# One inference step of a sparse-attention / linear-attention / PEER layer: all experts by matrix products in place of gathered expert rows

## The chip, the cores and the metric

The kernel runs on one core of a Trainium2 chip. A core has a matrix engine (TensorE, PE in the profile, with its weight loads as PEld), a vector engine (VectorE, DVE), a scalar engine (ScalarE, ACT), GpSimd (POOL), a sync engine that issues transfers (SP), and 16 DMA engines between device memory (HBM) and the on-chip memory. Products of PE go to a second on-chip memory, PSUM, of eight banks of 128 x 512 float32. Every tensor here is float32. The metric is device microseconds of one execution; the time of a kernel is the median of its runs.

## The reference

The layer works on 1024 prompt tokens and 32 sample tokens, 1056 in all, of width 1024. It has a gated linear attention, a sparse attention, a merge with a layer norm (its result is `h1`), and then the part that this change is about, PEER: each token retrieves 16 of 16384 one-neuron experts for each of 8 heads.

```python
q = (h @ w_pq).reshape(n, P_HEADS, 2, P_HALF)
s1 = jnp.einsum('nhd,hkd->nhk', q[:, :, 0], pk1)      # 128 scores of the first half key
s2 = jnp.einsum('nhd,hkd->nhk', q[:, :, 1], pk2)      # 128 scores of the second half key
v1, i1 = lax.top_k(s1, 16); v2, i2 = lax.top_k(s2, 16)
cand = v1[..., :, None] + v2[..., None, :]            # 256 sums for each head
sc, j = lax.top_k(cand, 16)
e = take_along_axis(i1*128 + i2, j)                   # 16 of 16384 experts for each head
g = softmax(sc)
a = gelu(einsum('nhkd,nd->nhk', pu[e], h))
out = einsum('nhk,nhkd->nd', g * a, pv[e])
h2 = layer_norm(alpha*h + out)
```

`pu` and `pv` are 16384 x 1024 each (67.1 MB). A token needs 128 rows of each of them.

## The kernel before, in words

`streaming_step` runs five parts one after the other, each in a block of its own that all engines leave together: `gated_linear`, `project_attention`, `sparse_attention`, `merge`, and `run_experts`. Only the last is changed. Tokens are cut into 9 tiles, eight of 128 and one of 32 (`ROWS`).

`run_experts` holds `h1` (tokens on partitions) and `h1T` (width on partitions). Its work is a list of 66 turns, one for each head of each tile (the sample tile takes two). `turns` writes the order out once and every engine walks it. In a turn:

- **POOL** (`turn`, L1328) copies 16 expert numbers for each of 128 tokens, then issues for each of the 16 picks one indirect transfer that fetches 128 rows of `pu`, one for each token (L1351), into a ring of 8 tiles `u_rows`, and one of `pv` for the turn before (L1357) into `v_rows`.
- **DVE** (L1614) multiplies each `u_rows` tile with `h1` and sums it to one dot product a token. When 16 are there, ACT makes the gelu (L1471) and DVE multiplies with the softmax weight (L1621).
- **ACT** (L1461) scales the identity by a column of those weights, so that `diag` has one weight for each token on its diagonal.
- **PE** (L1412) multiplies `diag` with the `v_rows` tile into PSUM `acc` (two products of 128 x 512 for each pick). The first product of a tile adds alpha times `h1` (L1407).
- At the end of a tile DVE takes `acc` out (L1634), runs `layer_norm` (L979 to L995), and SP stores the tile.

Between the rows the same engines also do the picking: PE multiplies `h1T` with 16 blocks of `w_pq` (L1379) for three groups of tiles (256, 512 and 288 tokens) and the result with the half keys (L1387), ACT copies both out of PSUM (L1440, L1447), and DVE runs `top16` (L1504 to L1511), `candidates` (50 sums of each head are enough) and the one-hot lookups of the expert numbers (L1596 to L1602).

`merge` comes just before and is the same in both kernels. Its products of 352 tokens (L1054) and of 512 columns (L1075) and its transposes of 128 x 128 (L1066) are read below.

Of the kernel before, what the change touches and what calls it, by code (L numbers as in the profile page):

```python
# [1128 lines left out]

def run_experts(nc, io, res, sem):  # L1130
# [7 lines left out]
    RING = 8  # L1138
    DG = 4
    MAIN = TILES - 1  # L1140
    GROUPS = [[0, 1], [2, 3, 4, 5], [6, 7, 8]]
    NB = 2 * PH
    NS = PH * PK * TS // P
    with ExitStack() as ctx:
        def sb(name, shape, dt=F32):
            return ctx.enter_context(nc.sbuf_tensor(name, shape, dt))
        wq = sb("w_pq_sb", [P, 2, KD, P])
        pk = sb("pk_sb", [P, NB, P])
        qT = sb("pqT", [P, 2, 4 * P])
        kw = sb("key_scores", [P, 2, 4, P])  # L1150
        v = sb("key_top", [P, 4, NB, PK])
        iu = sb("key_at", [P, 4, NB, PK], U32)
# [6 lines left out]
        ef = sb("expert_f", [P, PH, PK])  # L1159
        hot = sb("one_hot", [P, PK, NCAND])  # L1160
        iota = sb("iota_sb", [P, NCAND])
        tot = sb("total", [P, PH])
        smp_e = sb("sample_expert", [TS, PH * PK], U32)
        smp_w = sb("sample_weight", [TS, PH * PK])
        U = sb("u_rows", [P, RING, D])
        V = sb("v_rows", [P, RING, D])
        atu = sb("u_rows_at", [P, 2, PK], U32)
        atv = sb("v_rows_at", [P, 2, PK], U32)
        dots = sb("dots", [P, 2, PK])
        gl = sb("gelu", [P, PK])  # L1170
        wt = sb("expert_w", [P, 2, PK])
        dg = sb("diag", [P, DG, P])
        zero = sb("zero", [P, P])
        ai = sb("alpha_ident", [P, P])

        fold = sb("fold", [P, 2, TS])
        y = sb("y", [P, D])
        gain, offset = sb("ln2_g_sb", [P, D]), sb("ln2_b_sb", [P, D])
        st, mv = sb("ln2_st", [P, 12]), sb("ln2_mv", [P, 2])
        acc = ctx.enter_context(nc.psum_tensor("acc", [P, D], F32))  # L1180
        pq = ctx.enter_context(nc.psum_tensor("pq_ps", [P, 2, 512], F32))
        pss = ctx.enter_context(nc.psum_tensor("key_ps", [P, 2, 512], F32))
        ident, h1, h1T = res["ident"], res["h1"], res["h1T"]
        expert, weight = sb("expert", [P, TILES, PH * PK], U32), sb("weight", [P, TILES, PH * PK])
        experts = expert[:].rearrange("p t k -> p (t k)")
        weights = weight[:].rearrange("p t k -> p (t k)")
        u_in = [sem(f"u_in{j}") for j in range(RING)]
        v_in = [sem(f"v_in{j}") for j in range(RING)]
        wq_in = [sem("w_pq_in0"), sem("w_pq_in1")]
        (pk_in, ln_in, q_ready, q_copied, s_ready, s_copied, top_done, step, hot_step, hot_done, e_asked, e_given, picked,  # L1190
         at_set, pool_seen, dve_seen, dot_done, gelu_done, w_done, diag_done, v_used, sum_done, acc_read, y_step, y_ready, y_out,
         root_asked, root_given, const_set, spread) = (sem(n) for n in (
            "pk_in", "ln2_in", "pq_ready", "pq_copied", "key_ready", "key_copied", "top_done", "pick_step", "hot_step", "hot_done",
            "exp_asked", "exp_given", "picked", "at_set", "pool_seen", "dve_seen", "dot_done", "gelu_done", "w_done", "diag_done",
            "v_used", "sum_done", "acc_read", "y_step", "y_ready", "y_out", "root2_asked", "root2_given", "const_set", "spread"))

        head_picked = sem("head_picked")

        def group_tokens(g):
            a = GROUPS[g][0] * P  # L1200
            return a, a + sum(ROWS[t] for t in GROUPS[g])

        def queries(g):
            return [("query", g, b) for b in range(NB + 1)]

        def pick(t):  # L1210
            return [("pick", t, part) for part in range(PH + 2)]

        def spaced(items, n):
            return [items[len(items) * i // n:len(items) * (i + 1) // n] for i in range(n)]

        def extras(t):

            q1, q2 = queries(1), queries(2)
            steps = {0: pick(1)[0:1] + spread_over(pick(1)[1:], q1[0:8]), 1: q1[8:] + pick(2),
                     4: spread_over(pick(5), q2[0:8]), 5: q2[8:] + pick(6), SAMPLE: []}  # L1220
            if t == 0:

                return [pick(0)[2:]] + spaced(steps[0], PH - 1)
            return spaced(steps[t], PH if t < SAMPLE else 2) if t in steps else None

        def spread_over(one, two):

            at = [((i + 0.5) / len(x), k, x[i]) for k, x in enumerate((one, two)) for i in range(len(x))]
            return [step for _, _, step in sorted(at, key=lambda v: v[:2])]

        def after_rows(steps):

            rows = [[] for _ in range(PK)]
            for i, s in enumerate(steps):
                rows[(i + 1) * PK // (len(steps) + 1) - 1].append(s)
            return rows
        ALONE = after_rows([])

        def turns(eng, side, turn, boundary):


            for s in queries(0) + pick(0)[0:2]:
                side(s)
            for t in range(TILES):
                ex = extras(t)
                if ex is not None:
                    for h, steps in enumerate(ex):
                        turn(t * PH + h, h % 2, t, h, after_rows(steps))
                        close_turn(eng, t * PH + h, h % 2)
                        if h == 0 and t:  # L1250
                            boundary(t - 1)
                    continue

                beside = {0: (0,), 1: (1, 2), 6: (7, 8, 9), 7: ()}
                for h in (0, 1, 6, 7):
                    if h == 6:
                        with eng.Fori(0, (PH - 4) // 2) as pair:
                            for x in range(2):
                                n = pair * 2 + (t * PH + 2 + x)
                                turn(n, x, t, None, ALONE)  # L1260
                                side(("pick", t + 1, pair * 2 + (3 + x)))
                                close_turn(eng, n, x)
                    turn(t * PH + h, h % 2, t, h, ALONE)
                    for part in beside[h]:
                        side(("pick", t + 1, part))
                    close_turn(eng, t * PH + h, h % 2)
                    if h == 0:
                        boundary(t - 1)

            turn(MAIN * PH + 2, 0, None, 0, ALONE)  # L1270
            boundary(SAMPLE)

        closers = {}

        def close_turn(eng, n, b):
            if eng in closers:
                closers[eng](n, b)

        def rows_of(t):
            return ROWS[t]  # L1280

        with nc.Block() as block:
            @block.sync
            def _(sp):
                wv = io["w_pq"].rearrange("(k p) n -> p k n", p=P)

                def load(i):
                    if i >= 2:

                        sp.wait_ge(q_ready, i - 1)  # L1290
                    b = i % NB
                    sp.dma_start(wq[:, i % 2, :, :], wv[:, :, b * P:(b + 1) * P]).then_inc(wq_in[i % 2], 16)
                load(0)
                sp.dma_start(pk[:], io["pkT"]).then_inc(pk_in, 16)
                sp.dma_start(iota[:], io["iota"]).then_inc(pk_in, 16)
                load(1)
                for i in range(2, NB):
                    load(i)
                sp.dma_start(gain[:], io["ln2_g"].to_broadcast([P, D])).then_inc(ln_in, 16)
                sp.dma_start(offset[:], io["ln2_b"].to_broadcast([P, D])).then_inc(ln_in, 16)  # L1300
                for i in range(NB, 2 * NB):
                    load(i)

                def store(t):
                    sp.wait_ge(y_ready, t + 1)
                    dst = io["y_p"][t * P:(t + 1) * P, :] if t < SAMPLE else io["y_s"]
                    sp.dma_start(dst, y[0:ROWS[t], :]).then_inc(y_out, 16)
                store(0)
                store(1)
                store(2)  # L1310

                load(2 * NB)
                load(2 * NB + 1)
                store(3)
                for i in range(2 * NB + 2, 3 * NB):
                    load(i)
                for t in range(4, TILES):
                    store(t)
                sp.wait_ge(y_out, 16 * TILES)

            @block.gpsimd
            def _(pool):
                def hold(n):

                    if not isinstance(n, int):
                        pool.sem_inc(pool_seen, 1)
# [409 lines left out]
```

## Time and profile before

| | us |
|---|---|
| three runs | 4888.28, 4855.87, 4891.03 |
| median | 4888.28 |
| span of the profiled execution | 4854.9 |
| the run nearest to that span | 4855.87 |

The span is from the first to the last instruction of the profiled execution; the time of a run holds what lies around it too, about 1 us by the nearest run. In rows of the profile, PE and PEld are apart. A float32 matrix product shows as two MATMUL records and two LDWEIGHTS records, so counts of PE rows are halved to get products; a transpose shows as one of each. The duration of a PE row holds the drain of its last record, so a price is better read from the start of one row to the start of the next. "Idle before" is the time that the engine stood idle just ahead of the group, with what ended it.

### The profile page before, as it was taken

How to read it: one execution, taken by the hardware profiler on the slowest of the kernel's cores; microseconds unless marked ns; L12 is line 12 of the kernel's file. 1: busy time of each engine (PE TensorE's matmuls, PEld its weight loads, DVE VectorE, ACT ScalarE, POOL GpSimd, SP SyncE). 2: the span in 40 equal slices, each digit the busy share in tenths (PEclk: the TensorE clock that was granted, in tenths of full speed). 3: DMA queues.
4: the chain of work that ended last, by engine and by line, in shares of the span. 5: the costliest groups of instructions: out<-in, count | busy, mean ns of one | idle time of the engine just before them, and what ended most of it. 6: DMA issues, size and time to landing. Idle time of an engine off the chain costs nothing.

```text
span 4854.9 us, 35025 instructions
## 1 busy us (share of the span) xinstructions
PE 3808.4 (78%) x10196; PEld 1735.7 (36%) x10196; DVE 2587.8 (53%) x5932; ACT 821.8 (17%) x1886; POOL 2443.7 (50%) x2256
## 2 busy tenths in 40 slices
PE   9899898878999667888676667677778667667677
PEld 4444445545664523333222222223234222222222
DVE  0323239997214675666565465465556656445453
ACT  1210123332100111111111111111111111111111
POOL 0000000000000077777777777777777777777776
PEclk9889989987799889999999999999999999999999
DMA  2100100000210499999999999999999999999998
GB/s 82 36 2 2 55 19 20 14 7 1 70 35 27 128 340 347 354 333 332 355 364 363 366 367 360 367 372 362 362 364 388 352 355 355 359 359 353 352 368 320
DMA packets 405562, 1185.00 MB, mean 244 GB/s; under 512 B 39936, under 2 KB 125248, under 8 KB 405264
## 3 DMA queue, kind: packets, MB, share of 16 engines
q0 software_dynamic: 304384, 1107.96, 61.2%
q1 hardware_dynamic: 101008, 74.99, 5.1%
q8 instruction: 81, 1.33, 0.1%
q14 instruction: 89, 0.73, 0.0%
HBM read 1176.60 MB, written 6.20 MB: 244 GB/s over the span
## 4 chain that ended last, share of the span: by engine, by line
POOL 20%; DMA 17%; PE 15%; issue 9%; DVE 5%; ACT 1%; POOLq 0%; DVEq 0%; SPq 0%; ACTq 0%
DMA v_rows<-in_pv,v_rows_at 14%; PE acc L1412 11%; POOL u_rows L1351 10%; POOL v_rows L1357 9%; PE pq_ps L1379 4%; DMA u_rows<-in_pu,u_rows_at 2%; DVE u_rows L1614 1%; PE key_ps L1387 0%; DVE key_at L1507 0%; DVE one_hot L1600 0%; ACT diag L1461 0%; DVE one_hot L1596 0%; DVE key_top L1504 0%; DVE top_at L1507 0%; DVE expert_f L1602 0%
## 5 line engine op out<-in xcount | busy, mean ns | idle before, releaser
L1412 PE MATMUL acc<-v_rows,diag 128*128 128x512 f32 (+1 forms) x4224 | 2064.5, 623 | 840.6 <-DMA v_rows<-in_pv,v_rows_at 587.5
L1614 DVE CUSTOM_DVE_ANT_0 u_rows<-u_rows,late 128x1024 f32<-128x1024 f32 x1056 | 1274.2, 1226 | 1061.5 <-DMA u_rows<-in_pu,u_rows_at 1054.7
L1412 PEld LDWEIGHTS acc<-v_rows,diag 128*128 128x128 f32 (+1 forms) x4224 | 751.2, 192 | 2135.1 <-issue 1261.4
L1357 POOL DMA_INDIRECT v_rows<-in_pv,v_rows_at x1056 | 1225.1, 1160 | 325.3 <-issue 235.8
L1351 POOL DMA_INDIRECT u_rows<-in_pu,u_rows_at x1056 | 1179.8, 1117 | 369.9 <-issue 291.3
L1461 ACT ACTIVATE diag<-ident_sb,expert_w 128x128 f32<-128x128 f32 x1024 | 379.7, 397 | 1451.4 <-PE acc L1412 1364.6
L1338 POOL COPY u_rows_at<-expert 128x16 uint32<-128x16 uint32 (+1 forms) x66 | 20.2, 306 | 1193.2 <-DVE expert L1605 1180.8
L1379 PE MATMUL pq_ps<-xT_sb,w_pq_sb 128*128 128x256 f32 (+2 forms) x768 | 238.8, 465 | 8.2 <-DMA iota_sb<-in_iota 7.6
L306 POOL DMA_DIRECT2D out_gla_p<-gla_S x4 | 2.3, 587 | 480.9 <-DVE gla_S L630 480.9
L1504 DVE MAX8 key_top<-key_scores 128x8 f32<-128x128 f32 (+1 forms) x288 | 68.1, 283 | 271.2 <-ACT key_scores L1447 171.3
L930 DVE MAX8 m<-score 128x8 f32<-128x384 f32 (+6 forms) x209 | 183.4, 878 | 5.3
L744 PE MATMUL att_pg<-xT_sb,w_b 128*128 128x352 f32 x384 | 155.7, 571 | 34.9 <-DVE mT L968 34.9
L1379 PEld LDWEIGHTS pq_ps<-xT_sb,w_pq_sb 128*128 128x128 f32 x768 | 147.0, 193 | 97.2 <-issue 77.7
L932 DVE MATCH_REPLACE8 score<-m,score 128x384 f32<-128x384 f32 (+6 forms) x209 | 179.9, 861 | 0.0
L335 PE MATMUL gla_pp<-xT_sb,w_gk 128*128 128x352 f32 x384 | 163.3, 538 | 3.9 <-ACT late L458 3.6
L155 PE MATMUL zps<-w_dsa,xT_sb 128*128 128x512 f32 (+3 forms) x432 | 142.8, 491 | 8.4 <-DMA w_dsa<-in_w_in 8.4
L630 DVE SCALAR_TENSOR_TENSOR gla_S<-gla_S,dec,gla_pu 128x128 f32<-128x128 f32 x128 | 44.5, 348 | 171.7 <-PE gla_pu L403 168.3
L1075 PE MATMUL mg_pm<-w_out_sb,mT 128*128 128x512 f32 (+1 forms) x288 | 125.0, 593 | 1.7 <-DVE mT L1114 1.7
L744 PEld LDWEIGHTS att_pg<-xT_sb,w_b 128*128 128x128 f32 x384 | 90.4, 242 | 100.2 <-issue 76.6
L1054 PE MATMUL mg_pm<-xT_sb,w_merge 128*128 128x352 f32 x384 | 119.5, 465 | 5.6 <-DMA w_merge<-in_w_pa 5.6
L761 PE MATMUL att_ps<-kT,aqT 64*128 64x512 f32 (+3 forms) x192 | 98.0, 627 | 19.8 <-DVE mx L955 18.1
L1440 ACT COPY pqT<-pq_ps 128x256 f32<-128x256 f32 (+2 forms) x48 | 21.7, 452 | 525.0 <-PE pq_ps L1379 525.0
(207 smaller groups left out, 3045.9 us busy)
## 6 DMA issues: line engine op xcount, KB each, us to landing
w_pq_sb<-in_w_pq SPq DMA_DIRECT2D x48, 512.0 KB, 12.6
u_rows<-in_pu,u_rows_at POOLq DMA_INDIRECT x1056, 6.2
v_rows<-in_pv,v_rows_at POOLq DMA_INDIRECT x1056, 6.2
xT_sb<-in_xT SPq DMA_DIRECT2D x8, 528.0 KB, 7.0
w_gvr<-in_w_in SPq DMA_DIRECT2D x2, 2048.0 KB, 13.0
w_gk<-in_w_in SPq DMA_DIRECT2D x8, 512.0 KB, 6.1
w_dsa<-in_w_in SPq DMA_DIRECT2D x2, 2048.0 KB, 10.3
w_b<-in_w_in SPq DMA_DIRECT2D x8, 512.0 KB, 4.2
```

What stands on the lines that cost most here:

```text
L155: last = pe.matmul(zps[0:ROWS[t], t % 2, c * 512:c * 512 + b - a], xT[:, k, tok(t)], w[:, k, a:b], start=(k == 0), stop=(k == KD - 1))
L335: last = pe.matmul(pp[:, c, 0:b - a], wk[:, h % 2, part, kk, :], xT[:, kk, a:b], start=(kk == 0), stop=(kk == KD - 1))
L744: last = pe.matmul(pg[:, 0:b - a], wb[:, f % 2, lo + kk, :], rhs[:, kk, a:b], start=(kk == 0), stop=(kk == kn - 1))
L930: link.add(dve.max(m8[0:R, r % 2, :], s))
L932: link.add(dve.match_replace(s, m8[0:R, r % 2, :], s, GONE))
L1075: last = pe.matmul(pm[0:R, 2 * (t % 2) + c, :], mT[:, kk, tok(t)], wo[:, kk, c * 512:(c + 1) * 512], start=(kk == 0), stop=(kk == KD - 1))
L1351: pool.indirect_dma_start(out=U[:, j % RING, :], out_offset=None, in_=io["pu"], in_offset=bass.IndirectOffsetOnAxis(ap=atu[:, b, j:j + 1], ...
L1357: pool.indirect_dma_start(out=V[:, j % RING, :], out_offset=None, in_=io["pv"], in_offset=bass.IndirectOffsetOnAxis(ap=atv[:, b, j:j + 1], ...
L1379: last = pe.matmul(pq[:, i % 2, 0:e - a], wq[:, i % 2, kk, :], h1T[:, kk, a:e], start=(kk == 0), stop=(kk == KD - 1))
L1412: last = pe.matmul(acc[0:R, c * 512:(c + 1) * 512], dg[:, j % DG, 0:R], V[:, j % RING, c * 512:(c + 1) * 512], start=False, stop=False)
L1461: act.activation(dg[:, j % DG, 0:ROWS[tile]], src, ACT.Copy, scale=wt[:, 1 - b, j:j + 1]).then_inc(diag_done, 1)
L1614: dve.tensor_tensor_reduce(U[:, j % RING, :], U[:, j % RING, :], h1[:, t, :], 1.0, 0.0, ALU.mult, ALU.add, dots[:, b, j:j + 1]).then_inc(d ...
```

## The change

`run_experts` becomes two blocks, `expert_inputs` and `expert_outputs`, with two internal tensors in HBM between them (`act_spool` and `gate_spool`, 69 MB each). No row of `pu` or `pv` is gathered; both are read once, in blocks of 128 experts.

`expert_inputs` walks 128 blocks `b`. The 128 rows of `pu` are turned by eight transposes, copied out by ACT, and multiplied with `h1T` for all 1056 tokens in three column groups of 384, 384 and 288; ACT writes the gelu of each and SP stores the block. The first 16 blocks also carry the 16 query blocks of the picking, in the same column groups. From block 25 on each column group also carries a gate quad: for each of four tokens one product of two 128 x 128 one-hot matrices (picks on partitions, the number of the second half key scaled by the softmax weight, and the number of the first half key), which gives the token's weight for each of the 16384 experts; ACT copies it out, and SP stores 32 tokens at a time (2 MB).

```diff
+                turn(0)
+                for b in range(NBLK):
+                    if b + 1 < NBLK:
+                        turn(b + 1)
+                    pe.wait_ge(tp_taken, 2 * (b + 1))
+                    for cg in range(3):
+                        product(unit(b, cg), cg, puT[:, b % 2])
+                        if 1 <= b <= NB:
+                            scores(b - 1, cg)
+                        work = gate_work(b, cg)
+                        if work:
+                            if work[1] < 0:
+                                turn_picks(work[0])
+                            else:
+                                gate_quad(*work)
                     if b < NB:
...
+                        for cg in range(3):
+                            product(query_unit(b, cg), cg, wq[:, b % 2])
...
+                def product(n, cg, w):
+                    if n >= 3:
+                        pe.wait_ge(u_taken, n - 2)
+                    a, e = CG[cg]
+                    for k in range(KD):
+                        last = pe.matmul(ups[:, n % 3, 0:e - a], w[:, k, :], h1T[:, k, a:e], start=(k == 0), stop=(k == KD - 1))
...
+                    for x in range(4):
+                        y = r % 4 * 4 + x
+                        last = pe.matmul(gps[:, gq % 2, x * P:(x + 1) * P], oh2[:, gi % 2, y, :], oh1[:, gi % 2, y, :], start=True, stop=True)
```

DVE does the picking as before, now for all tiles at once, and makes the one-hot matrices 16 tokens at a time:

```diff
+                    dve.tensor_tensor(oh1[:, gi % 2], keys_f[:].unsqueeze(1).to_broadcast([P, 16, P]),
+                                      picksT[:, t % 2, 0, j * 16:j * 16 + 16].unsqueeze(2).to_broadcast([P, 16, P]), ALU.is_equal)
+                    for x in range(16):
+                        at = j * 16 + x
+                        last = dve.tensor_scalar(oh2[:, gi % 2, x, :], keys_f[:], picksT[:, t % 2, 1, at:at + 1], picksT[:, t % 2, 2, at:at + 1],
+                                                 ALU.is_equal, ALU.mult)
```

`expert_outputs` walks 32 steps of four blocks. SP loads the gates (pieces of 512 bytes), the activations and the rows of `pv`; DVE multiplies gates and activations (`weigh`); PE multiplies with `pv` for each of eight 128-wide slices of the output; DVE adds each PSUM tile to `acc`, which starts as alpha times `h1T`. In the last step the sums are transposed back, and `layer_norm` and the stores follow tile by tile.

```diff
+                    sp.dma_start(g[:, s % 2], gv[:, :, s * EB * 32:(s + 1) * EB * 32]).then_inc(g_in[s % 2], 16)
+                    if s >= 3:
+                        sp.wait_ge(v_ready, 24 * (s - 2))
+                    sp.dma_start(w[:, s % 3], av[:, s * EB:(s + 1) * EB, :]).then_inc(a_in[s % 3], 16)
+                    sp.dma_start(pv[:, s % 3], pvv[:, s * EB:(s + 1) * EB, :]).then_inc(pv_in[s % 3], 16)
...
+                    for d in range(KD):
+                        n = s * 24 + cg * KD + d
+                        if n >= BANKS:
+                            pe.wait_ge(v_taken, n - BANKS + 1)
+                        for c in range(EB):
+                            last = pe.matmul(vps[:, n % BANKS, 0:e - a], pv[:, s % 3, c, d * P:(d + 1) * P], w[:, s % 3, c, a:e],
+                                             start=(c == 0), stop=(c == EB - 1))
+                        last.then_inc(v_ready, 1)
...
+                    dve.tensor_tensor(x, x, g[:, s % 2].rearrange("p m (c t) -> p c m t", t=32), ALU.mult).then_inc(weighted, 1)
...
+                            ins = dve.tensor_tensor(acc[:, d, a:e], acc[:, d, a:e], vps[:, n % BANKS, 0:e - a], ALU.add)
```

Removed with the gathers are the `u_rows` and `v_rows` rings, the copies of expert numbers on POOL, the dot products of L1614, `diag` of L1461 and the products of L1412. POOL is left with two instructions at the start.

## Rows read from the trace of the kernel before

**Rows 1.** Page: span, busy us (share) xinstructions by engine, chain by engine.
```profile
span 4854.9 us, 35025 instructions
PE 3808.4 (78%) x10196; PEld 1735.7 (36%) x10196; DVE 2587.8 (53%) x5932; ACT 821.8 (17%) x1886; POOL 2443.7 (50%) x2256
...
POOL 20%; DMA 17%; PE 15%; issue 9%; DVE 5%; ACT 1%; POOLq 0%; DVEq 0%; SPq 0%; ACTq 0%
```

**Rows 2.** Windows, expert stage: us, busy (xcount) by engine, PEclk, DMA share, GB/s.
```profile
1593.00:4855.00 3262.00, 2370.75 (x5352) 950.45 (x5352) 1846.83 (x4463) 496.29 (x1290) 2438.92 (x2244) 0.96 0.94 350
```

**Rows 3.** Page, DMA queue of the gathers: packets, MB, share of 16 engines.
```profile
q0 software_dynamic: 304384, 1107.96, 61.2%
```

**Rows 4.** Page, groups: count | busy us, mean ns | idle before, releaser.
```profile
L1412 PE MATMUL acc<-v_rows,diag 128*128 128x512 f32 (+1 forms) x4224 | 2064.5, 623 | 840.6 <-DMA v_rows<-in_pv,v_rows_at 587.5
L1614 DVE CUSTOM_DVE_ANT_0 u_rows<-u_rows,late 128x1024 f32<-128x1024 f32 x1056 | 1274.2, 1226 | 1061.5 <-DMA u_rows<-in_pu,u_rows_at 1054.7
...
L1357 POOL DMA_INDIRECT v_rows<-in_pv,v_rows_at x1056 | 1225.1, 1160 | 325.3 <-issue 235.8
```

**Rows 5.** PE timeline in merge: start us, us, engine, line, shape, xrecords.
```profile
1288.36 4.90 PE L1054 MATMUL mg_pm<-xT_sb,w_merge 128*128 128x352 f32 x16
...
1295.46 4.90 PE L1054 MATMUL mg_pm<-xT_sb,w_merge 128*128 128x352 f32 x16
```

**Rows 6.** PE timeline, end of merge: 512-column products and transposes.
```profile
1496.54 13.90 PE L1075 MATMUL mg_pm<-w_out_sb,mT 128*128 128x512 f32 x32
1510.28 1.04 PE L1066 MATMUL mg_pm<-ident_sb,late 128*128 128x128 f32 x8
1511.15 13.90 PE L1075 MATMUL mg_pm<-w_out_sb,mT 128*128 128x512 f32 x32
```

**Rows 7.** PE timeline, start of the expert stage: queries and key scores.
```profile
1599.01 9.61 PE L1379 MATMUL pq_ps<-xT_sb,w_pq_sb 128*128 128x256 f32 x32 [7.58 <-DMA iota_sb<-in_iota]
...
1612.74 0.61 PE L1387 MATMUL key_ps<-pk_sb,pqT 128*128 128x128 f32 x4
1613.18 3.62 PE L1379 MATMUL pq_ps<-xT_sb,w_pq_sb 128*128 128x256 f32 x16
1616.64 0.61 PE L1387 MATMUL key_ps<-pk_sb,pqT 128*128 128x128 f32 x4
```

**Rows 8.** Windows over the queries, columns as in rows 2.
```profile
1613.18:1636.58 23.40, 23.40 (x122) 20.92 (x121) 17.03 (x96) 4.47 (x13) 0.00 (x0) 1.00 0.48 135
```

**Rows 9.** Sparse attention: windows, and one PE timeline row of transposes.
```profile
1171.00:1264.00 93.00, 91.16 (x334) 60.11 (x334) 39.39 (x91) 25.08 (x49) 0.00 (x0) 0.50 0.00 1
```
```profile
1190.80 1.92 PE L773 MATMUL att_pt<-ident_sb,probs 128*128 128x128 f32 x8
```

**Rows 10.** Groups of DVE and ACT, columns as in rows 4.
```profile
L1600 DVE TENSOR_TENSOR one_hot<-one_hot,cand_e 128x800 f32<-128x800 f32 (+1 forms) x69 | 68.3, 990 | 4.1 <-DVE one_hot L1596 0.2
...
L1440 ACT COPY pqT<-pq_ps 128x512 f32<-128x512 f32 (+1 forms) x32 | 15.7, 492 | 467.3 <-PE pq_ps L1379 467.3
...
L1521 DVE TENSOR_SCALAR key_at_f<-key_at_f 128x128 f32<-128x128 f32 (+1 forms) x8 | 1.8, 226 | 0.3
```
```profile
L1112 DVE TENSOR_TENSOR gated<-sig,mg_pm 128x352 f32<-128x352 f32 x24 | 12.5, 522 | 154.6 <-ACT sig L1088 154.6
```

**Rows 11.** DMA issues: count, KB each, us to landing; page, then 1595:1665 alone.
```profile
w_pq_sb<-in_w_pq SPq DMA_DIRECT2D x48, 512.0 KB, 12.6
...
w_gvr<-in_w_in SPq DMA_DIRECT2D x2, 2048.0 KB, 13.0
...
out_y_p<-y SPq DMA_DIRECT2D x8, 512.0 KB, 6.6
```
```profile
w_pq_sb<-in_w_pq SPq DMA_DIRECT2D x16, 512.0 KB, 4.0
```

**Rows 12.** DVE timeline: first and last instructions of a tile's layer norm.
```profile
1570.17 1.29 DVE L983 BATCH_NORM_STATS2 ln_st<-late 128x6 f32<-128x512 f32 x2
...
1574.47 1.22 DVE L995 TENSOR_TENSOR late<-late,ln_b_sb 128x1024 f32<-128x1024 f32 x1
```

More of the change, by code:

```diff
@@ L1197, in run_experts @@
[L1197 to L1271, printed above, removed]
@@ L1294, in _, with query_weights @@
+                def query_weights(q):
+                    sp.dma_start(wq[:, q % 2, :, :], wv[:, :, q * P:(q + 1) * P]).then_inc(wq_in[q % 2], 16)
+                rows(0)
+                rows(1)
+                query_weights(0)
                 sp.dma_start(pk[:], io["pkT"]).then_inc(pk_in, 16)
                 sp.dma_start(iota[:], io["iota"]).then_inc(pk_in, 16)
[L1296 to L1299, printed above, removed]
@@ L1313, in _ @@
[L1313 to L1319, printed above, removed]
+                rows(2)
+                query_weights(1)
+                stored = 0
+                for b in range(NBLK):
+                    if b + 3 < NBLK:
+                        sp.wait_ge(tp_ready, 2 * (b + 1))
+                        rows(b + 3)
+                    sp.wait_ge(u_taken, unit(b, 2) + 1)
+                    sp.dma_start(a_spool[b], act_st[:, b % 3, :]).then_inc(a_out[b % 3], 16)
+                    if b + 2 < NB:
+                        sp.wait_ge(u_ready, query_unit(b, 2) + 1)
+                        query_weights(b + 2)
+                    done = sum(1 for x in range(b + 1) for cg in range(3) if (gate_work(x, cg) or (0, -1))[1] >= 0)
+                    while stored < NT // 32 and 8 * (stored + 1) <= done:
+                        sp.wait_ge(g_taken, 8 * (stored + 1))
+                        sp.dma_start(g_spool[stored].rearrange("p (b t) -> p b t", t=32), gst[:, stored % 2]).then_inc(g_out[stored % 2], 16)
+                        stored += 1
@@ new lines, in scores @@
+                def scores(q, cg):
+                    act.wait_ge(s_ready, 3 * q + cg + 1)
+                    if q >= 2 and cg == 0:
+                        act.wait_ge(top_done, q - 1)
+                    sv = sps[:, 0:3 * P].rearrange("p (x k) -> p x k", k=P)
+                    full = [t for t in S3[cg] if ROWS[t] == P]
+                    last = act.copy(kw[:, q % 2, full[0]:full[-1] + 1, :], sv[:, 0:len(full), :])
+                    if len(full) < 3:
+                        last = act.copy(kw[0:TS, q % 2, SAMPLE, :], sv[0:TS, 2, :])
+                    last.then_inc(s_taken, 1)
```

621 lines of the change are left out of this document (320 added, 301 removed).

## The prediction

> **What bounds the kernel now.** I read the page's span, busy times and chain first. No engine is busy throughout: PE has 78% of the span, DVE 53%, POOL 50%, and the chain is spread over POOL, DMA, PE and issue [rows 1]. Such a chain says that something they share sets the pace. The window over the expert stage names it: from 1593 us to the end, 3262 us, two thirds of the kernel, the 16 DMA engines are 94% busy at 350 GB/s [rows 2]. The queue of the gathers moved 1108 MB [rows 3], which is 1056 tokens x 128 picks x 2 rows x 4 KB; at 350 GB/s that alone is 3166 us. The groups agree: DVE's dot products stand idle for 1062 us, 1055 of it for `u_rows`; PE's products with `v_rows` stand idle for 841 us, 588 of it for `v_rows`; POOL needs 1.16 us for each issue [rows 4]. So the stage is bound by gathered bytes, and the reader is to see that PE, its largest user of time, is not the bound there. What is bought by taking the bytes away is at most these 3262 us less the time of what comes instead.
>
> **What the change removes.** All of it: the gathered bytes, the issues, the dot products, `diag` and the products of L1412. The bytes that remain are 67 MB each of `pu` and `pv`, and 69 MB written and read back for each spool, 410 MB; at 350 GB/s that is 1.2 ms [rows 2], beside more than 4 ms of PE work below.
>
> **What it adds on PE.** The price of a column comes from dense stretches. In merge, 24 records (12 products of 352 columns) go from 1288.36 to 1295.46: 592 ns each, 1.681 ns a column [rows 5]. 32 records (16 products of 512) go from 1496.54 to 1510.28: 859 ns, 1.678 a column [rows 6]. In the queries, 8 products of 256 go from 1613.18 to 1616.64: 432 ns, 1.69 a column [rows 7]. The new products have 384 and 288 columns, between these; I take 1.68. All weight loads and waits are in these starts, so nothing is added for them.
>
> - One block of 128 experts: 8 products x 1056 columns x 1.68 = 14.19 us. `expert_inputs` has 128 blocks: 1817 us. Sixteen query blocks of the same size: 227 us.
> - `expert_outputs`: 32 steps x 8 slices x 4 blocks x 1056 columns is the same number of columns: 1817 us.
> - 1024 transposes of `pu`: eight take 1510.28 to 1511.15, 109 ns each [rows 6]: 112 us. The 27 of the picks: 3 us.
> - Small products of 128 columns, two of which take 1612.74 to 1613.18, 0.22 us each [rows 7]: 144 key scores 32 us, 1056 gate products 232 us.
>
> `expert_inputs` is then 1817 + 227 + 112 + 3 + 32 + 232 = 2423 us of PE, `expert_outputs` 1817 us. The lower bound of the small ones is the column price, 0.215 us, 6 us less in all. The upper bound comes from the sparse attention, where the granted clock was 0.50, half of the 2.4 GHz level, although PE was 98% busy [rows 9]: transposes took 1.92 / 8 = 0.24 us there, 2.2 times as long. At that ratio the small work costs 1.2 x 379 = 455 us more. I take the low price, since the stretch nearest in kind, 256-column products with small ones between, has clock 1.00 [rows 8], and 14.2 of the 17.9 us of a gate block (below) are large products.
>
> The Trainium skill ("TensorE: Matmul & The Clock Gate", section "Part 4: PE-mode transpose") says that transposes do not count as activity that keeps the clock up. The trace agrees as far as it goes, a busy PE at 0.50 [rows 9], though that stretch holds short products as well. By the rule the blocks of transposes could run at the lower level, 6381 as in the first rival; by the eight that stand between long products [rows 6] they do not, 5926.
>
> **What hides the rest.** In a gate block of 17.9 us (14.19 + 0.87 + 12 x 0.22 + 0.2 for switching), ACT has two copies of `pu`, three gelus and three gate copies, at most 512 wide, at 0.49 us [rows 10]: 4 us. DVE makes the one-hots of 16 tokens for each four column groups, 24 us: one operation of 2048 elements (2.56 x 0.99 = 2.5 us) and 16 of 128 (0.23 each) [rows 10], 6.2 us. The picking is what it was: of the 1847 us of DVE in the stage [rows 2], 1274 were dot products [rows 4], so it and the norms took at most 573, 64 a tile. One-hots and picking are 114 us a tile, and a tile's gates are spread over 12 blocks, 215 us; two sets of buffers even it out. In an output step of 56.8 us DVE has 24 additions of about 0.52 us and one product of 4224 elements, 5 us by the 800-element rate [rows 10]: 18 us. If that cover were gone, PE would stand still once a step for the 5 us of `weigh`, 160 us; it comes after the first of three column groups, with the next loads done, so I cost it at nothing. PE's waits on PSUM, with the whole PE queue behind them, are for tiles that ACT or DVE emptied three to six products of 1 to 5 us earlier; late next would be ACT, at 4 of 17.9 us.
>
> Loads: an output step moves 6.3 MB on SP's queue. Pieces of 512 bytes moved 135 GB/s at a DMA share of 0.48 beside queries [rows 8], so 6.3 MB would need about 23 us of 56.8. SP issues in order, with `w` and `pv` waiting for the products three steps back, so two steps stand loaded ahead. `pu` and the stores are 1.85 MB a gate block, 6.6 us by the same ratio.
>
> **What it adds at the ends.** The expert stage starts as before: the last transposes of merge end 7.58 us ahead of 1599.01, at 1591.4 [rows 7]. About 6 us for the first `pu` rows and 2 to 3 for turning them give 1600 for the first product. Between the blocks nothing can overlap: the last spool store (6.6 us by the stored outputs [rows 11]), then gates and activations of the first step (4.2 MB; 2 MB took 13.0, so 26), then `weigh` 5 us, and some 2 us of barrier: 40 us, bounds 25 and 80. At the end seven tiles of layer norm stand behind the last product (two tiles go beside it): from 1570.17 to 1575.69, 5.6 us each with the wait ahead [rows 12], plus transposes, copy and last store: 46 us, up to 60 if each store holds up the buffer after next.
>
> **Sum.** 1600 + 2423 + 40 + 1817 + 46 = 5926 us, against a span of 4854.9 in the profiled execution. About 1 us lies around a span. The median of the runs before is 0.7% above the profiled execution; I add nothing for that, since gathers are gone. So 5926, slower by some 21%. The change exchanges 3262 us bound by bytes for 4326 bound by columns: of 16384 experts a token uses at most 128.
>
> **Rivals.**
> 1. *Small products and transposes pull the clock down, or load their weights in the open.* For: the stretch of rows 9. Against: the stretch of rows 8. Price up to 455 us in the inputs: 6381. Chance 0.10.
> 2. *The 512-byte gate pieces set the step.* For: the same pieces took 12.6 us for 512 KB under load [rows 11]; 2.1 MB would be 52 and the other two loads 13 each, 78 us against 56.8: 32 x 21 = 680 more, 6606. Against: alone they took 4.0, so a step 43. It decides from 112 GB/s. Chance 0.06.
> 3. *The clock does not stay at its high level through 4 ms of dense products.* The dense stretch shown at 1.00 is 23 us long [rows 8]. The mean over the expert stage was 0.96 [rows 2]; at that, 4240 / 0.96 is 177 more: 6103. Chance 0.06.
> 4. *Not slower: a product costs half.* If one column of a float32 product cost 0.84 ns in the new shapes, the 3861 us of large products would halve: 5926 - 1930 = 3996, faster. It decides at 1.21 ns, where the saving is 1070. Against: three shapes give 1.68 to 1.69 [rows 5 to 7], whatever the width. Chance 0.03. The Trainium skill ("Perfetto Trace Analysis", section "Engine Utilization") halves the array's output rate for its float32 passes, from 307.2 G elements a second; over 128 rows that is 0.83 ns a column, an estimate from that page, by which the sum would be this rival's. The trace has 0.84 ns for one record and two records for each product, so the page's rate holds for a pass and the product costs twice that.
>
> The forecast as it stands, 5880 to 6000, has 0.72; 0.03 is left for a mishap I did not see.
>
> **Numbers.** The range reaches from 5880 (junction and tail at their low bounds, 20 less, and half a per cent of PE's work, by which the three shapes differ) to 6200, which takes in the third rival and half the price of the first; the second, the fourth and the rest of the first are left out. A change of 1% is about what a measurement can tell from none. Slower by over 1% needs the sum above 4937: all cases but the fourth, 0.96; within 1% 0.01; faster 0.03.
>
> **What would show it.** In the profile after, PE should be over 95% busy from 1600 us to near the end, at clock 1.00, with DMA share under 0.5. `unit_ps` and `out_ps` products should start every 645 ns (384 columns); a gate quad should take 0.9 us; `expert_inputs` should end near 4020. Idle PE before `out_ps` with `gate_in` as its releaser shows the second rival; PEclk under 1 in the slices shows the first or third; product starts under 500 ns show the fourth. I would be wrong by the whole argument if PE stood idle for DVE's one-hots.

## The result and the profile after

The changed kernel takes 5949.3 us in the median (5928.6 to 5953.7) against 4883.6 us before. The ratio is 1.219, with a 95% interval of 1.215 to 1.223. The profiled execution has a span of 5951.9 us.

The page after: span, busy times, three rows of the forty slices, and the chain by engine.

```profile
span 5951.9 us, 53285 instructions
PE 5736.3 (96%) x21423; PEld 3670.4 (62%) x21423; DVE 2238.6 (38%) x5671; ACT 875.4 (15%) x1668; POOL 5.2 (0%) x14
...
PE   9899988899999999999999999998999999999997
...
PEclk8779988859999999999999999999999999999998
DMA  2001000011111112232222222225333333333320
...
PE 31%; DVE 1%; DMA 0%; SPq 0%; ACT 0%; issue 0%; DVEq 0%
```

Where several engines shared the chain before [rows 1], PE alone is left: 96% busy, and over 90% in each slice from the ninth on but for one dent and the last slice. The DMA engines, 94% busy in the expert stage before [rows 2], are mostly at two to three tenths. The chain ends at PE's 31% because it is followed back only to the border between the two new blocks.

The windows after, by stage (columns as in rows 2): a stretch of gate blocks, the border, a stretch of output steps, and the end.

```profile
3000.00:3900.00 900.00, 900.00 (x4004) 638.84 (x4004) 365.40 (x1069) 217.58 (x413) 0.00 (x0) 1.00 0.29 104
...
4020.00:4100.00 80.00, 53.72 (x177) 33.74 (x176) 6.78 (x5) 5.25 (x11) 0.00 (x0) 0.83 0.51 171
4100.00:5000.00 900.00, 900.00 (x3046) 578.55 (x3045) 266.90 (x397) 0.00 (x0) 0.00 (x0) 1.00 0.36 118
...
5850.00:5952.00 102.00, 69.40 (x262) 46.24 (x260) 57.66 (x96) 12.10 (x19) 0.00 (x0) 0.81 0.11 43
```

PE is busy for 900 of 900 us in both, at a granted clock of 1.00. One gate block in PE's timeline after (start, us, line, shape, records) shows how:

```profile
3004.81 1.04 PE L1281 MATMUL turn_ps<-ident_sb,pu_rows 128*128 128x128 f32 x8
3005.68 5.33 PE L1289 MATMUL unit_ps<-xT_sb,pu_turned 128*128 128x384 f32 x16
3010.84 1.05 PE L1322 MATMUL gate_ps<-first_hot,second_hot 128*128 128x128 f32 x8
3011.73 5.33 PE L1289 MATMUL unit_ps<-xT_sb,pu_turned 128*128 128x384 f32 x16
3016.89 1.05 PE L1322 MATMUL gate_ps<-first_hot,second_hot 128*128 128x128 f32 x8
3017.79 4.05 PE L1289 MATMUL unit_ps<-xT_sb,pu_turned 128*128 128x288 f32 x16
3021.67 1.05 PE L1322 MATMUL gate_ps<-first_hot,second_hot 128*128 128x128 f32 x8
3022.56 1.04 PE L1281 MATMUL turn_ps<-ident_sb,pu_rows 128*128 128x128 f32 x8
```

From start to start, eight products of 384 columns take 5.16 us, 645 ns each; eight of 288 take 3.88 us, 485 each; a quad of four gate products 0.90 us, and eight transposes 0.87. The block takes 17.75 us (3004.81 to 3022.56). These are the prices of [rows 5 to 7], to the per cent.

The borders of the stages, from PE's timeline, and in the last row from the chain:

```profile
1618.12 1.06 PE L1066 MATMUL mg_pm<-ident_sb,late 32*128 32x32 f32 x8 [5.74 <-DVE late L995]
1623.65 3.82 PE L1281 MATMUL turn_ps<-ident_sb,pu_rows 128*128 128x128 f32 x16 [4.47 <-DMA pu_rows<-in_pu]
...
4039.57 19.86 PE L1289 MATMUL unit_ps<-xT_sb,pu_turned 128*128 128x384 f32 x69
4085.70 9.66 PE L1583 MATMUL out_ps<-weighted,pv_rows 128*128 128x384 f32 x22 [26.28 <-DMA pv_rows<-in_pv]
```
```profile
5892.96 15.52 PE out_ps L1583 x64
```

So merge ends at 1619.2, the inputs at 4059.4, the outputs begin at 4085.7 and end at 5908.5, and 43.4 us are left for the layer norms.

### The profile page after: what moved, and what is told of

It is laid out like the page before. It is cut to its first block and busy times, and to the rows that moved or that the text cites. A ratio compares the mean times of both kernels' runs of the same rounds, so it can differ in the third digit from the quotient of the medians.

```text
span 5951.9 us, 53285 instructions
## 1 busy us (share of the span) xinstructions
PE 5736.3 (96%) x21423; PEld 3670.4 (62%) x21423; DVE 2238.6 (38%) x5671; ACT 875.4 (15%) x1668; POOL 5.2 (0%) x14
## 5 line engine op out<-in xcount | busy, mean ns | idle before, releaser
L1289 PE MATMUL unit_ps<-xT_sb,pu_turned 128*128 128x384 f32 (+1 forms) x6144 | 1876.8, 460 | 0.0
L1583 PE MATMUL out_ps<-weighted,pv_rows 128*128 128x384 f32 (+1 forms) x6144 | 1820.5, 460 | 26.3 <-DMA pv_rows<-in_pv 26.3
L1583 PEld LDWEIGHTS out_ps<-weighted,pv_rows 128*128 128x128 f32 x6144 | 1168.2, 190 | 677.5 <-DMA pv_rows<-in_pv 26.7
L1289 PEld LDWEIGHTS unit_ps<-xT_sb,pu_turned 128*128 128x128 f32 x6144 | 1141.0, 190 | 578.2 <-issue 0.9
L1634 DVE TENSOR_TENSOR xT_sb<-xT_sb,out_ps 128x384 f32<-128x384 f32 x744 | 384.6, 521 | 1232.6 <-PE out_ps L1583 1232.5
L1393 ACT ACTIVATE act_out<-unit_ps 128x384 f32<-128x384 f32 (+1 forms) x384 | 178.3, 464 | 1563.6 <-PE unit_ps L1289 1563.6
L1322 PEld LDWEIGHTS gate_ps<-first_hot,second_hot 128*128 128x128 f32 x2112 | 277.3, 192 | 56.8
L1322 PE MATMUL gate_ps<-first_hot,second_hot 128*128 128x128 f32 x2112 | 278.3, 275 | 0.0
L1502 DVE TENSOR_SCALAR second_hot<-key_numbers,picks_turned 128x128 f32<-128x128 f32 x1056 | 276.4, 344 | 0.0
L1289 PE MATMUL unit_ps<-xT_sb,w_pq_sb 128*128 128x384 f32 (+1 forms) x768 | 231.4, 461 | 0.0
```

The source lines that it names most:

```text
L1289: last = pe.matmul(ups[:, n % 3, 0:e - a], w[:, k, :], h1T[:, k, a:e], start=(k == 0), stop=(k == KD - 1))
L1322: last = pe.matmul(gps[:, gq % 2, x * P:(x + 1) * P], oh2[:, gi % 2, y, :], oh1[:, gi % 2, y, :], start=True, stop=True)
L1393: act.activation(act_st[:, b % 3, a:e], ups[:, n % 3, 0:e - a], ACT.Gelu).then_inc(u_taken, 1)
L1502: last = dve.tensor_scalar(oh2[:, gi % 2, x, :], keys_f[:], picksT[:, t % 2, 1, at:at + 1], picksT[:, t % 2, 2, at:at + 1], ALU.is_equal, ...
L1583: last = pe.matmul(vps[:, n % BANKS, 0:e - a], pv[:, s % 3, c, d * P:(d + 1) * P], w[:, s % 3, c, a:e], start=(c == 0), stop=(c == EB - 1))
L1634: ins = dve.tensor_tensor(acc[:, d, a:e], acc[:, d, a:e], vps[:, n % BANKS, 0:e - a], ALU.add)
```

## The experiments

The unchanged part of the kernel ends at another time in each execution (1594 to 1619 us in the traces below), which blurs effects of a per cent. Where terms are compared I take the expert stage alone: the span less the end of merge's last transposes. It is 4332.7 us for the changed kernel (5951.9 - 1619.2) and 3263.5 for the one before (4854.9 - 1591.4 [rows 7]).

### One gate product of four

```diff
-                    for x in range(4):
+                    for x in range(1):
...
-  act.copy(gst[...], gps[:, gq % 2, :].rearrange("p (t b) -> p b t", t=4))
+  act.copy(gst[...], gps[:, gq % 2, 0:P].unsqueeze(2).to_broadcast([P, P, 4]))
```

> The changed kernel with one gate product of four in each quad (ACT copies that one four times, so the gates of three tokens of four are wrong); all else stays. Theory (PE's instructions lie end to end, each small product costs its 0.224 us): 792 products fewer, 177 us less, 5772. Rival (the gate part is paced by DVE's one-hots or ACT's copies, and PE's products fill that time): within 30 us of 5949.

Measured: 5757 us, and the expert stage 4154.9 us (5758.5 - 1603.6): 177.8 less, where 177 was expected. The gates lie on PE's path with their full price, 0.224 us each.

### Every block turned twice

```diff
-                        for k in range(4):
+                        for k in (0, 1, 2, 3, 0, 1, 2, 3):
                             last = pe.transpose(tp[:, hf, k * P:(k + 1) * P], ...)
```

> The changed kernel with every block of pu turned twice into the same PSUM tile; the outputs stay the same. Theory (a transpose between long products costs 0.109 us and the clock stays): 1024 more, 112 us more, 6061. Rival (transposes pull the clock to its lower level): the granted clock of the input blocks falls under 0.9 and the 2048 transposes cost 0.24 us, 380 us more or above, 6330 and up.

Measured: 6039 us; expert stage 4444.0 us (6039.1 - 1595.1), 111.3 more. Two rows of its timeline, and the window over its gate blocks:

```profile
3002.70 1.91 PE L1281 MATMUL turn_ps<-ident_sb,pu_rows 128*128 128x128 f32 x16
3004.45 5.33 PE L1289 MATMUL unit_ps<-xT_sb,pu_turned 128*128 128x384 f32 x16
```
```profile
2400.00:3900.00 1500.00, 1500.00 (x6982) 1082.99 (x6981) 582.46 (x1741) 359.07 (x653) 0.00 (x0) 1.00 0.27 96
```

Sixteen transposes take 1.75 us, the same 109 ns each, and the clock stays at 1.00. The first rival falls even with twice the transposes.

### Gates in pieces of 128 bytes

```diff
-  sp.dma_start(g[:, s % 2], gv[:, :, s * EB * 32:(s + 1) * EB * 32]).then_inc(g_in[s % 2], 16)
+  for i in range(EB):
+      sp.dma_start(g[:, s % 2, :, i * 32:i * 32 + 32], gv[:, :, (s * EB + i) * 32:(s * EB + i + 1) * 32]).then_inc(g_in[s % 2], 16)
```

> The changed kernel with the gates of an output step loaded in pieces of 128 bytes in place of 512, in four transfers; same bytes, four times the pieces. Theory A (the loads of a step have slack: the three land in 11.7, 7.7 and 12.4 us in a step of 56.8, and pieces are not the cost): no change, 5949 within 30. Theory B (the second rival of the prediction, only further off: time goes with the number of pieces): gates 47 us, all three 67, 10 us a step over PE, 320 more, 6270, and PE idle before out_ps.

Measured: 5949.9 us; expert stage 4338.7, 6 us more. The window over output steps, first of the changed kernel, then of this one:

```profile
4200.00:5800.00 1600.00, 1600.00 (x5409) 1027.49 (x5408) 472.39 (x704) 0.00 (x0) 0.00 (x0) 1.00 0.34 112
```
```profile
4200.00:5800.00 1600.00, 1600.00 (x5411) 1028.90 (x5410) 472.62 (x705) 0.00 (x0) 0.00 (x0) 1.00 0.43 112
```

Four times the pieces of the gates, a third of a step's bytes, raise the DMA share from 0.34 to 0.43 and leave PE at 1600 of 1600. The second rival is further off than the landing times of [rows 11] made it: the engines are busy a quarter more, and the step does not wait for them.

### Half of each row

This and the next three start from the kernel before: they ask what bound it.

```diff
-  pool.indirect_dma_start(out=U[:, j % RING, :], ...)
+  pool.indirect_dma_start(out=U[:, j % RING, 0:D // 2], ...)
... (the same for V; pu and pv are 512 wide; both rings are zeroed once at the start)
```

> The kernel before, with only the first 512 elements of each row of pu and pv gathered (the rings' second halves are zero, so the outputs are not the reference's); every issue, dot product and product of PE stays. Theory (the expert stage before was bound by gathered bytes, 1108 MB at 350 GB/s): 554 MB need 1583 us, and the next largest user of the stage sets it, POOL with 2439 us busy or PE with 2371, so the stage falls from 3262 to 2450 to 2700 us and the kernel to 4050 to 4300. Rival (the stage is bound by the number of issues or of rows, not by their bytes): within 1% of 4884.

Measured: 4987 us, ratio 1.021 (1.012 to 1.029) to before: not faster at all, with half the bytes. My theory fell. The window 1700 to 4000 us, of before and of this kernel, and POOL's issues of this kernel and, in the last row, of L1351 before:

```profile
1700.00:4000.00 2300.00, 1704.46 (x3822) 684.14 (x3823) 1343.27 (x3254) 353.03 (x928) 1779.69 (x1631) 0.97 0.97 358
```
```profile
1700.00:4000.00 2300.00, 1655.52 (x3688) 670.29 (x3687) 1318.53 (x3299) 338.02 (x890) 1801.19 (x1567) 0.95 0.61 176
```
```profile
L1357 POOL DMA_INDIRECT v_rows<-in_pv,v_rows_at x1056 | 1397.5, 1323 | 322.8 <-issue 241.8 <-PE acc L1412 80.7 <-POOL v_rows_at L1342 0.3
L1351 POOL DMA_INDIRECT u_rows<-in_pu,u_rows_at x1056 | 1136.0, 1076 | 353.3 <-issue 297.4 <-POOL v_rows_at L1342 27.4 <-DVE dots L1616 25.1
```
```profile
L1351 POOL DMA_INDIRECT u_rows<-in_pu,u_rows_at x1056 | 1179.8, 1117 | 369.9 <-issue 291.3
```

The DMA share falls from 0.97 to 0.61 and the pace stays. So a DMA share near 1 was no proof. The 115 us that it is slower (3378.6 us of expert stage) sit in POOL: L1357 takes 1.323 us in the mean where it took 1.160 [rows 4], 172 us more over all, and L1351 44 us less. The idle time ahead of both is 19 us less, and the first issue comes some 10 us later behind merge (104 us for 94), beside the zeroing.

### Every second issue left out

```diff
-                    for j in range(PK):
+                    for j in range(0, PK, 2):
                         if not last:
... (the waits for the tiles that are not fetched go with them)
```

> The kernel before with every second indirect transfer of pu and of pv left out (those tiles of the rings stay zero, so the outputs are not the reference's); dot products, diag and products of PE all stay, as do full rows. It moves the same 554 MB as half_rows, with half its issues. Theory (POOL's issues set the expert stage before, some 3 us for a pair with the 0.30 us between them, whatever the row's length): the pair's time is spread over two turns' steps, so the stage falls until PE's 2371 us or DVE's chain set it: 2400 to 2750 us, kernel 4000 to 4350. Rival (the rings' round trip, issue to landing to use to the next issue, sets it): within 3% of 4884.

Measured: 4027 us, ratio 0.827 (0.821 to 0.833); expert stage 2428.8 us, 835 less, with as many bytes as the half rows. Its window 1700 to 4000 us:

```profile
1700.00:4000.00 2300.00, 2096.11 (x4995) 931.83 (x4996) 1739.54 (x4107) 480.90 (x1248) 1490.14 (x1187) 0.97 0.73 250
```

PE is busy for 91% of it and POOL for 65%, so POOL no longer sets the pace. Bytes did not set it before; issues or rows did. Both are halved here, and the next run parts them.

### Short dot products

```diff
-  dve.tensor_tensor_reduce(U[:, j % RING, :], U[:, j % RING, :], h1[:, t, :], ...)
+  dve.tensor_tensor_reduce(U[:, j % RING, 0:P], U[:, j % RING, 0:P], h1[:, t, 0:P], ...)
```

> The kernel before with the dot products over the first 128 of 1024 elements (so the weights are wrong); gathers and everything else stay. An issue on POOL takes 0.93 us at least and 1.14 in the mean. Theory A (DVE's work beside it stretches POOL's issues): the mean falls to under 1.0 and the kernel by 250 us or more, 4630 or below. Theory B (something else, such as the DMA queue's own pace at 350 GB/s, stretches them): mean within 0.05 of 1.14, kernel within 2% of 4884.

Measured: 4550 us, ratio 0.934 (0.927 to 0.942); expert stage 2935.1, 328 less, with every byte, every row and every issue in place. Its window 1700 to 4000 us, POOL's two groups, and three of its issues in order:

```profile
1700.00:4000.00 2300.00, 1828.22 (x4150) 732.16 (x4151) 698.94 (x3632) 389.51 (x1016) 1656.59 (x1813) 0.98 1.01 397
```
```profile
L1351 POOL DMA_INDIRECT u_rows<-in_pu,u_rows_at x1056 | 1014.9, 961 | 425.5 <-issue 241.3 <-DVE dots L1614 142.2 <-PE acc L1412 26.8
L1357 POOL DMA_INDIRECT v_rows<-in_pv,v_rows_at x1056 | 1013.9, 960 | 331.0 <-issue 281.7 <-PE acc L1412 45.7 <-DVE dots L1614 3.4
```
```profile
3000.94 0.94 POOL L1351 DMA_INDIRECT u_rows<-in_pu,u_rows_at  x1 [0.30 <-issue]
3002.19 0.94 POOL L1357 DMA_INDIRECT v_rows<-in_pv,v_rows_at  x1 [0.30 <-issue]
3003.43 0.94 POOL L1351 DMA_INDIRECT u_rows<-in_pu,u_rows_at  x1 [0.31 <-issue]
```

The DMA engines move 397 GB/s where they moved 358, so neither rows nor bytes were their limit before. DVE's dot product, 1.23 us long before and 0.29 here, was what stretched the issues: their mean falls from 1.16 and 1.12 to 0.96, next to the 0.94 of an undisturbed one. The trace of before shows how. From 1700 to 4400 us, 795 issues began while a dot product ran and took 1.34 us in the mean: 1.10 us where it had 0.2 to 0.4 us left, 1.50 with 0.6 to 0.8 left, 1.70 with 0.8 to 1.0. The 473 in which one began took 0.94. Four rows of `half_rows` have both cases, with 0.89 us left for the first issue:

```profile
3004.25 1.23 DVE L1616 CUSTOM_DVE_ANT_0 u_rows<-u_rows,late 128x1024 f32<-128x1024 f32 x1 [2.11 <-DMA u_rows<-in_pu,u_rows_at]
3004.59 1.70 POOL L1357 DMA_INDIRECT v_rows<-in_pv,v_rows_at  x1 [0.30 <-PE acc L1412]
3006.60 0.95 POOL L1351 DMA_INDIRECT u_rows<-in_pu,u_rows_at  x1 [0.30 <-issue]
3007.07 1.23 DVE L1616 CUSTOM_DVE_ANT_0 u_rows<-u_rows,late 128x1024 f32<-128x1024 f32 x1 [1.59 <-DMA u_rows<-in_pu,u_rows_at]
```

So an issue waits for the rest of a dot product that is under way. This also tells why L1357 grew in `half_rows`: 58% of its issues began there with over 0.2 us of a dot product left, 32% before.

The Trainium skill ("SBUF — State Buffer", section "Who interferes with whom") says that a DVE operation with both inputs in SBUF contends with GpSimd's reads, and calls the ports that the two share an exclusive lock. The dot product has two such inputs, and an indirect transfer reads its row numbers there; the waits above agree, the port itself no run here shows. The same section of the Trainium skill has `tensor_tensor`, of two inputs too, not stall a transfer in a probe; here the measured waits decide.

### Both: half rows and short dot products

> half_rows and short_dots together: half of each row, and dot products over 128 elements (outputs not the reference's); all issues stay. Theory A (with DVE short, POOL's issues at 0.94 + 0.30 us set the stage, 2112 of them 2620 us, and bytes do not matter): within 100 us of short_dots, 4450 to 4570. Theory B (with DVE short, bytes at some 397 GB/s set the stage): half the bytes take the stage down to PE's 2371 us busy or POOL's 2620, with POOL's issues stretched less: 4300 or below.

Measured: 4501 us, ratio 0.922 (0.915 to 0.929); expert stage 2885.9 us (4504.8 - 1618.9), 49 less than with whole rows. Its window 1700 to 4000 us:

```profile
1700.00:4000.00 2300.00, 1857.43 (x4248) 753.43 (x4246) 719.14 (x3719) 399.22 (x1039) 1703.25 (x1847) 0.98 0.70 207
```

Half the bytes are worth 49 us of 2935 once DVE is out of the way, some 60 if the first issue, 10 us later behind the zeroing, is counted, though the DMA share was 1.01 without that. Theory A holds. What set the stage before is POOL: 1056 x (1.160 + 1.117 + 2 x 0.30) = 3038 us, of the 3146 from its first issue to its last.

### Operands in bfloat16

The remaining four start from the changed kernel and shorten the operands of its products. Units: ACT's copy writes the turned `pu` in bfloat16, DVE makes a bfloat16 copy of `h1T`, both one-hots are bfloat16; the queries, from which the experts are picked, stay float32.

```diff
-        puT = sb("pu_turned", [P, 2, KD, P])
+        puT = sb("pu_turned", [P, 2, KD, P], mybir.dt.bfloat16)
+        hb = sb("h1T_short", [P, KD, NT], mybir.dt.bfloat16)
...
-        oh1 = sb("first_hot", [P, 2, 16, P])
+        oh1 = sb("first_hot", [P, 2, 16, P], mybir.dt.bfloat16)
... (oh2 likewise)
```

> The changed kernel with the operands of expert_inputs in bfloat16: puT (ACT's copy rounds), a bfloat16 copy of h1T for the unit products (DVE makes it, some 10 us at the start; the queries stay float32), and both one-hot matrices. Theory (PE is bound by columns at 1.68 ns for float32, two records of two passes each; a bfloat16 product is one record of one pass): unit products 1817 to some 470 us, gates 236 to 60 to 120, so PE's part of the inputs falls from 2430 to some 950; then DVE, with some 925 us of picking and one-hots that stand in one chain for each tile, paces the gate blocks at about 120 us a tile: inputs 1400 to 1600 us, total 4900 to 5150. Rival (weight loads or issue set the price of a product, not its columns): total within 5% of 5949.

Measured: 4670 us, ratio to before 0.959 (0.953 to 0.964); expert stage 3067.7, 1265 less than the changed kernel's; the time is 230 us under the low end expected. Two stretches of its PE timeline, and the window over its gate blocks:

```profile
2315.80 0.39 PE L1325 MATMUL gate_ps<-first_hot,second_hot 128*128 128x128 bf16 x4
2316.03 1.46 PE L1292 MATMUL unit_ps<-h1T_short,pu_turned 128*128 128x384 bf16 x8
2317.32 0.39 PE L1325 MATMUL gate_ps<-first_hot,second_hot 128*128 128x128 bf16 x4
2317.55 1.14 PE L1292 MATMUL unit_ps<-h1T_short,pu_turned 128*128 128x288 bf16 x8
2319.10 0.40 PE L1325 MATMUL gate_ps<-first_hot,second_hot 128*128 128x128 bf16 x4 [0.41 <-DVE second_hot L1507]
```
```profile
1960.00:2700.00 740.00, 543.10 (x4062) 391.98 (x4061) 685.46 (x2123) 380.01 (x752) 0.00 (x0) 0.88 0.60 222
```

One record a product in place of two, and eight products of 384 columns in 1.29 us: 161 ns, a quarter of 645. That alone would not clear the weight loads, which are halved in number and shorter too (102 ns in the mean, 190 before). What clears them is that the price goes by the columns from 256 to 512 [rows 5 to 7], with loads of one shape. Now DVE is 93% busy in the gate blocks and PE waits for its one-hots, 191 us in all; a tile takes 91 to 93 us, not the 120 that I gave it.

Outputs: DVE's product is written in bfloat16, and ACT, idle there, copies `pv` to bfloat16.

```diff
+                for s in range(NS):
+                    act.wait_ge(pv_in[s % 2], 16 * (s // 2 + 1))
...
+                    act.copy(pvb[:, s % 2], pv[:, s % 2]).then_inc(short, 1)
```

> The changed kernel with the operands of expert_outputs in bfloat16: DVE's product of gates and activations is written in bfloat16, and ACT, idle there, copies the rows of pv to bfloat16. Theory: PE needs 14 to 16 us a step in place of 56.8; DVE has 17 us and the 16 DMA engines 6.3 MB, 18 us at 350 GB/s, so a step takes 20 to 25 us and the outputs 640 to 800 us in place of 1823: total 4770 to 4930. Rival (the loads, landing one after the other on SP's queue, 32 us a step, become the bound): 1020 us, total 5150.

Measured: 4704 us, ratio 0.966 (0.960 to 0.971); expert stage 3100.5, 1232 less, and 66 us under the low end expected. The window over its output steps:

```profile
4100.00:4600.00 500.00, 427.40 (x2683) 268.83 (x2681) 443.32 (x699) 100.54 (x28) 0.00 (x0) 0.95 1.09 360
```

The steps go at the pace of the loads now, by the trace: the chain from 4250 to 4400 us is SP's queue, where an issue of the activations takes some 16 us (53%), the landing of `pv` (38%) and ACT's copy (10%), one step each 17.8 us. PE itself waits for DVE's additions, 73 of the 500 us, which come late behind `weigh` and its load. The DMA share of 1.09 at 360 GB/s is no proof, as above; whether bytes or the round of loading `pv` (14.2 us) and copying it (3.6 us) sets the step, no run here parts. The rival of three loads one after the other (1020 us) falls: the outputs take 587.

> Both of the bfloat16 edits together. Theory (the two stages are apart, their gains add): 5949 less both gains, 3650 to 4100, faster than the kernel before (4884) by 16 to 25%. Rival (price by weight loads): 5600 and up.

Measured: 3440 us (3425 to 3440), ratio to before 0.705 (0.702 to 0.709); expert stage 1834.8 us (3438.2 - 1603.4). The two gains add: 4332.7 - 1265.0 - 1232.2 = 1835.5. The range expected, 3650 to 4100, was too high because those of its two parts were. With this, the change beats the kernel before by 30%. A column costs a quarter, so PE sets the pace only in the first blocks, with their float32 queries (346 of 350 us busy there in `short_in`); of the plan only copies are added, and two sets of buffers stand in place of three in the outputs. The operands are rounded to bfloat16, which those of the kernel before are not, and no run gave that kernel the same.

Last, the key numbers in bfloat16 too:

```diff
-        keys_f = sb("key_numbers", [P, P])
+        keys_f = sb("key_numbers", [P, P], mybir.dt.bfloat16)
```

> short_both with the key numbers 0 to 127, which the one-hots are compared with, in bfloat16 too. Theory (in the gate blocks DVE is 93% busy, so its one-hots set the pace, and a shorter operand makes them quicker): the 0.34 us of a second_hot falls to 0.2, 150 us over all, and the kernel to 3290 to 3350. Rival (DVE's rate does not go by the operand's type): 3440 within 1%.

Measured: 3398 us, ratio 0.698 (0.691 to 0.705); expert stage 1789.9 us, 45 less than `short_both`. The one-hot group of both, first with float32 keys:

```profile
L1507 DVE TENSOR_SCALAR second_hot<-key_numbers,picks_turned 128x128 bf16<-128x128 f32 x1056 | 276.1, 342 | 0.0
```
```profile
L1507 DVE TENSOR_SCALAR second_hot<-key_numbers,picks_turned 128x128 bf16<-128x128 bf16 x1056 | 241.1, 307 | 0.0
```

0.342 us fell to 0.307, not to 0.2: 35 us over all, and DVE's wait ahead of `first_hot` fell by another 10 (50 to 41), together the gain. DVE does set the pace, and the type of this operand is a tenth of its price.

## Why the prediction was right

The range held and so did the large terms of the sum, each against its own stage:

| term | forecast | measured |
|---|---|---|
| end of merge | 1591.4 | 1619.2 |
| from there to the end of the inputs | 2432 | 2440 |
| between the blocks | 40 | 26.3 |
| outputs | 1817 | 1823 |
| after the last product | 46 | 43.4 |

Behind merge the forecast has 4335 us and the trace 4333. That this is so close is in part luck: +8, +6, -14 and -3 nearly cancel.

- *The price of a column.* Right to the per cent, at three new shapes. It carried 3861 of the 4326 us, so the whole forecast stood on it.
- *Small products and transposes.* Right: 0.224 and 0.109 us, and both runs that changed their number moved by number times price (177.8 and 111.3 us).
- *What is hidden.* Right, with one size off: DVE's sixteen small one-hots cost 0.344 us each and not 0.226, 7.8 us a group of 16 tokens and not 6.2. It stayed covered in float32; with bfloat16 products it is the bound.
- *Between the blocks.* 40 was too much, and "nothing can overlap" was wrong. The first load is issued 3.5 us after the last product (4059.4 to 4062.98), where the last store and the barrier were put at 8.6. The loads of `gate_spool`, `act_spool` and `pv` land within 23 us of that (4085.70), and `weigh`, 5 us of the sum, runs while `pv` still lands (4080.54 to 4085.10). The low end of the range took 20 us off here and at the tail; only 15 of them, 40 to 25, are worked out.
- *The unchanged part.* This is the largest miss, 28 us, more than the 26 by which the span went past the sum. I added nothing for the run that was profiled, 0.7% under the median before, and its time was the lowest of the three. The same code differs in its granted clock from run to run. The window 130 to 510 us, before and after:

```profile
130.00:510.00 380.00, 349.87 (x1143) 161.61 (x1143) 112.63 (x286) 53.64 (x114) 4.54 (x8) 0.87 0.03 10
```
```profile
130.00:510.00 380.00, 351.73 (x1080) 162.99 (x1078) 104.42 (x251) 50.98 (x106) 3.37 (x6) 0.79 0.03 10
```

  In the same 380 us at 0.79 PE gets through 1080 records where it got through 1143 at 0.87. With the 32 us by which the median before lies over that run, the sum would have come to 5958, against a median of 5949.
- *The step that failed* is the first part: "So the stage is bound by gathered bytes". It was bound by POOL's issues, stretched by DVE's dot products. The page had the rows for it, 1.16 us for an issue of L1357 [rows 4] and 1.12 of L1351 (shown at `half_rows`), and 2439 us of POOL stood in [rows 2]; I read a chain spread over several engines as a sign of something shared, and did not add the 0.30 between issues to POOL's time, which the page shows as issue time ahead of L1357: 236 us there. The sum did not rest on it, since the change removes bytes and issues alike. It would have misled any smaller change: by my reading, half the bytes would have saved the kernel before 600 to 800 us, and they saved nothing.
- *The rivals.* The first fell in `turn_twice`, the second in `gate_pieces`, the third by the whole stretches, a granted clock of 1.00 with PE busy for 2434 of 2434 us (1625 to 4059) and for 1821 of 1822 (4086 to 5908), the fourth by 645 ns a product. The Trainium skill's half rate ("Perfetto Trace Analysis", section "Engine Utilization") holds for a record, as weighed: its full rate of 307.2 G elements over 128 rows is 0.417 ns a column, an estimate from that page; the bfloat16 products take 161 / 384 = 0.42, and a float32 product takes four times that, in two records.

## What to carry to other kernels

Before a gather is replaced by dense products, multiply the columns by the price of a column in that type: here the plan loses 22% in float32, where columns set the time, and wins 30% with operands in bfloat16, where DVE and the loads do. The price can be read from any dense stretch of the old kernel, from start to start; it held for new shapes within a per cent. And a DMA share near 1 names a suspect, not a bound: look at what issues the transfers, add the gaps between its issues to its busy time, and ask which other engine's work stretches an issue.

## What the runs showed of the hardware

- An indirect transfer of 128 rows costs POOL 0.94 us and 0.30 to the next, whether rows are 2 or 4 KB. One that begins while a dot product with two inputs in SBUF runs on DVE waits for the rest of it: 1.70 us with 0.8 to 1.0 us left. One in which a dot product begins is not stretched (0.94). The mean rose to 1.16 so, to 1.32 for one of the two with half rows, and to 1.35 with half the issues.
- With undisturbed issues the DMA engines moved 397 GB/s of gathered rows at a share of 1.01, where 350 to 358 had looked full.
- Transposes between long products kept the clock at 1.00, even sixteen in a row; a stretch of short products and transposes ran at 0.50 with PE 98% busy [rows 9].
